# Paged attention: the value pages are issued from ScalarE's program, SyncE's queue keeps the key pages

## The chip, the cores and the metric

The program runs on one core of one Trainium2 chip. The metric is the device time of one execution in microseconds (us). A core has a tensor engine (PE, with weight loads shown apart as PEld), VectorE (DVE), ScalarE (ACT), GpSimd (POOL) and SyncE (SP). Each runs its own program in order and waits on semaphores. 16 DMA engines move data between HBM and SBUF; here SP, ACT and POOL hand them work.

## What is computed

One decoder step of a hybrid trunk, on a prompt of 256 tokens and on 8 samples of 8 tokens, each sample with 1024 past positions in a paged cache. The part that matters here is the attention of the samples:

```python
past_k = cache_k[l][page_table].reshape(dec_b, past_len, ATT_HEADS, HEAD_DIM)
past_v = cache_v[l][page_table].reshape(dec_b, past_len, ATT_HEADS, HEAD_DIM)
...
z = einsum('bqhd,bkhd->bhqk', q, k) * scale + b_h
log_1m = where(causal, log_sigmoid(-z), 0.0)
later = cumsum(log_1m, axis=3, reverse=True) - log_1m
w = where(causal, exp(log_sigmoid(z) + later), 0.0)
out = einsum('bhqk,bkhd->bqhd', w, v)
```

A page holds 128 positions of 8 heads of 128 numbers: 512 KB of float32. A sample has 8 key pages and 8 value pages, so the 8 samples read 64 pages of each.

## The kernel before

The program runs in stages: modulation and the combined projection (to about 629 us), attention (to about 931 us), the state space branch, the merge, and the feed-forward part. All engines' programs are written out by hand; semaphores order them.

The attention stage is one loop over the samples on every engine. Pass `i` has a front, which takes in the keys of sample `i`, and a back, which finishes sample `j = i - 1` and head `j` of the prompt. A first pass has only a front (`attend(0, back=False)`), seven passes have both, a last one only a back (`attend(SB, front=False)`).

- **PE** (L933 to L1053): `flip(p)` (L946) transposes key page `p` of sample `i`, 8 transposes into two PSUM banks. `score(n, m)` (L961) takes two pages with the queries. `turn_scores` (L971) transposes the finished scores `z_rows`; `head_scores` (L980 to L984), `sums` (L991 to L997), `outputs` (L1002 to L1014: weights times the value pages `vpage`, last the new values `vnew`) and `turn_outputs` (L1027) finish sample `j`. Their order in a pass: flip 0, score(j, 3), flip 1, `turn_scores`, `head_scores`, flip 2, score(i, 0), flips 3 and 4, score(i, 1), `sums`, flips 5 and 6, score(i, 2), `outputs`, flip 7, `turn_outputs`.
- **ACT** (L1304 to L1363): `copy_scores` (L1316, PSUM to `z_rows`, which `turn_scores` waits for), `read_page(0)` and `(1)` (L1311, half of each flipped page to `kTp`; DVE copies the other half), `softplus` (L1321 to L1325), `read_page` 2 to 4, `weights` (L1329, L1331), `read_page` 5 and 6, `copy_outputs` (L1335), `read_page(7)`.
- **DVE and POOL** work on scores and masks between these.
- **SP** (L485 to L507) issues all pages. A key page goes into one of three slots (`KSLOTS`), once the page three before it in that slot has been flipped (`k_flipped`). The eight value slots and `vnew` may be overwritten once `outputs` of the sample before is through (`pv_rows`). SP waits for that at page 0 of the pass (L497), issues `vnew`, and then the value pages of sample `j` between the key pages of sample `i`, by the table `values`. Before each page it reads its number from SBUF (`value_load`, L483).

SP also waits for `v_stored` before key page 2 of the first sample, as that slot overlays `vtok`, and for `k_stored` before the value pages, which overlay `kstage`. POOL stores both.

```python
if back and p == 0:
    sp.wait_ge(S["pv_rows"], j + 1)
    sp.dma_start(vnew[:], ...)
if back:
    for n in values[p]:
        sp.dma_start(vpage[n][:], cv[page(j, n)]...)
```

Of the kernel before, what the change touches and what calls it, by code (L numbers as in the profile page):

```python
# [11 lines left out]
ds = bass.ds  # L12
# [4 lines left out]
SB, ST = 8, 8  # L17
# [6 lines left out]
PAGE, PAGES = 128, 8  # L24
# [60 lines left out]
def hybrid_step(nc, x_prompt, x_sample, cache_k, cache_v, state_ssm_re, state_ssm_im, state_conv, page_table,  # L85
# [5 lines left out]
    n_phys = cache_k.shape[1]  # L91
    S = {}

    def sem(name):
        S[name] = nc.alloc_semaphore(name)
        return S[name]
# [4 lines left out]
    def at(name, shape, offset, dtype=F32):  # L101
        return nc.alloc_sbuf_tensor_at(name, shape, dtype, offset=base + offset)
# [24 lines left out]
    pages = at("pages", [1, SB * PAGES], small + 15680, I32)  # L127
# [49 lines left out]
    vpage = [at(f"vpage{i}", [P, AW], r_ring + i * 4096) for i in range(PAGES)]  # L177
# [15 lines left out]
    vnew = at("vnew", [ST, AW], r_small2)  # L193
# [82 lines left out]
    vpage_landed = [sem(f"vpage_landed{i}") for i in range(PAGES)]  # L276
# [52 lines left out]
    def last_in_slot(p):  # L329

        return p - KSLOTS if p >= KSLOTS else max(range(p, PAGES, KSLOTS)) - PAGES
# [93 lines left out]
    def width(sources):  # L425
        return sum(w for _, w in sources)
# [3 lines left out]
    with block:  # L430

        @block.sync
        def _(sp):
# [15 lines left out]
            for a, b in ((0, b_ada), (96, ln1_g), (112, ln1_b)):  # L449
                n = b.shape[1] // P  # L450
                sp.dma_start(pr[a:a + n, 0, :], b[0].rearrange("(r c) -> r c", c=P)).then_inc(lp, 16)
            for a, b in ((0, conv_b), (88, ln2_g), (104, ln2_b), (120, b_glu)):
                n = b.shape[1] // P
# [22 lines left out]
            sp.wait_ge(S["pages_landed"], 16)  # L476
            sp.wait_ge(S["chunk_done"], 2 + GLU)
            ck = cache_k[0].rearrange("n t h d -> n t (h d)")
            cv = cache_v[0].rearrange("n t h d -> n t (h d)")
            vs = v_sample[0].rearrange("b t h d -> b t (h d)")  # L480

            def page(i, p):
                return ds(sp.value_load(pages[0:1, ds(i * PAGES + p, 1)], min_val=0, max_val=n_phys - 1), 1)  # L483

            def attend(i, front=True, back=True):  # L485

                j = i - 1
                values = ((0,), (1,), (2, 3), (4,), (5,), (6, 7), (), ())
                for p in range(PAGES):
                    if front:  # L490
                        here = page(i, p)
                        if not back and p == 2:
                            sp.wait_ge(S["v_stored"], 32)
                        sp.wait_ge(S["k_flipped"], i * PAGES + (last_in_slot(p) + 1 + KSLOTS))
                        sp.dma_start(kpage[p % KSLOTS][:], ck[here].rearrange("n t c -> (n t) c")).then_inc(kpage_landed[p % KSLOTS], 16)
                    if back and p == 0:
                        sp.wait_ge(S["pv_rows"], j + 1)  # L497
                        sp.dma_start(vnew[:], vs[ds(j, 1)].rearrange("b t c -> (b t) c")).then_inc(S["vnew_landed"], 16)
                    if back:
                        for n in values[p]:  # L500
                            sp.dma_start(vpage[n][:], cv[page(j, n)].rearrange("n t c -> (n t) c")).then_inc(vpage_landed[n], 16)

            attend(0, back=False)
            sp.wait_ge(S["k_stored"], 32)
            with sp.Fori(1, SB) as i:
                attend(i)
            attend(SB, front=False)  # L507


            sp.wait_ge(S["s_pv"], SB + 1)  # L510
# [81 lines left out]
            for o, r in ((conv_prompt[0], 0), (conv_sample[0], 2)):  # L592
                n = o.shape[0] * 2
                sp.dma_start(o.rearrange("b i (r c) -> r (b i) c", c=P), rows_t[:, r:r + n, :]).then_inc(S["rows_stored"], 16)
            for n in range(4):
                sp.wait_ge(S["flips_read"], 63 + 3 * n)
                c = slice(n * 512, n * 512 + 512)
# [216 lines left out]
        def _(pe):  # L814
# [3 lines left out]
            def turn(turns, ready=None):  # L818

                for n, (sources, rows, _) in enumerate(turns):  # L820
                    if ready and n in ready:
                        ready[n]()
                    if turned[0] >= 4:
                        pe.wait_ge(S["flips_read"], turned[0] - 3)
                    b, c = bank[4 + turned[0] % 4], 0
                    for src, w in sources:
                        k = src.shape[0]
                        last = t.transpose(b[0:rows, c:c + w], src, ident[0:k, 0:k])  # L828
                        c += w
                    last.then_inc(S["flipped"], 1)  # L830
                    turned[0] += 1
# [332 lines left out]
            for q, nj in enumerate(QUARTERS):  # L1164
                n0 = first_of[f"up{q}"]
                passes(pe, f"up{q}", None, 0, lambda i, _, n0=n0: [products(i, n0, cc, KD, hH, hL, (S["h2_ready"], 0) if cc == 0 and n0 == FFN else None) for cc in range(4)])
                n0 = first_of[f"down{q}"]
                passes(pe, f"down{q}", None, 0, lambda i, _, n0=n0, nj=nj, d=down: [products(i, n0, cc, nj, fH, fL, (S["f_ready"], d + 1) if cc == 0 else None)
                                                                              for cc in range(4)])
                down += nj  # L1170
# [6 lines left out]
        def _(act):  # L1177
# [127 lines left out]
            def attend(i, front=True, back=True):  # L1305
                j = i - 1

                def read_page(p):
                    act.wait_ge(S["k_flipped"], i * PAGES + (p + KSLOTS + 1))
                    act.wait_ge(S["scored"], i * (PAGES // 2) + (p // 2 + 1))  # L1310
                    a.activation(kTp[p % 2][:, 4:8, :].rearrange("p h k -> p (h k)"), bank[1 if p % 2 == 0 else 6][:], ACT.Copy).then_inc(S["kt_act"], 1)  # L1311

                def copy_scores():
                    act.wait_ge(S["scored"], j * (PAGES // 2) + 5)
                    act.wait_ge(S["z_turned"], j + 1)
                    a.activation(z_rows[:], bank[7][:], ACT.Copy).then_inc(S["z_copied"], 1)  # L1316

                def softplus():

                    act.wait_ge(S["s_e_in"], j + 2)  # L1320
                    own.mark(a.activation(se[:], se[:], ACT.Exp))  # L1321
                    act.wait_ge(S["p_exp_in"], j + 1)
                    own.step(a.activation(pe_[:], pe_[:], ACT.Exp))
                    a.activation(pe_[:], pe_[:], ACT.Ln, bias=1.0).then_inc(S["p_ln"], 1)
                    a.activation(se[:], se[:], ACT.Ln, bias=1.0).then_inc(S["s_ln"], 1)  # L1325

                def weights():
                    act.wait_ge(S["p_arg"], j + 1)
                    a.activation(pe_[:], pe_[:], ACT.Exp).then_inc(S["p_w"], 1)  # L1329
                    act.wait_ge(S["s_arg"], j + 1)  # L1330
                    a.activation(se[:], se[:], ACT.Exp).then_inc(S["s_w"], 1)  # L1331

                def copy_outputs():
                    act.wait_ge(S["pv_rows"], j + 2)
                    a.activation(o_rows[:], bank[5][:], ACT.Copy).then_inc(S["o_act"], 1)  # L1335

                if back:
                    copy_scores()
                if front:
                    read_page(0)  # L1340
                    read_page(1)
                if back:
                    softplus()
                if front:
                    read_page(2)
                    read_page(3)
                    read_page(4)
                if back:
                    weights()
                if front:  # L1350
                    read_page(5)
                    read_page(6)
                if back:
                    copy_outputs()
                if front:
                    read_page(7)

            attend(0, back=False)
            with act.Fori(1, SB) as i:
                own.begin(i, 2, first=1)  # L1360
                attend(i)
                own.end(SB - 1)
            attend(SB, front=False)  # L1363


# [743 lines left out]
```

## Time and profile before

| | us |
|---|---|
| runs of the kernel before (3) | 2668.91, 2674.21, 2675.73 |
| their median | 2674.21 |
| the profiled execution's own time | 2669.05 |
| its span, first to last instruction | 2667.4 |
| TensorE's mean granted clock in it | 0.916 of full |

PE is busy for 2311.8 us (87% of the span), DVE for 1458.5, ACT for 926.2 and POOL for 225.8. The 16 DMA engines moved 451.54 MB, 169 GB/s over the span. The two kinds of page transfer (64 each of 512 KB) land 5.6 and 5.8 us after their issue in the median. In the views a line such as L1311 is that of the kernel before; `a <- b` after an idle time names what ended it.

### The profile page before, as it was taken

The page shows a single profiled execution, that of the slowest core. Times are in us where ns is not written, and L with a number is a line of the kernel's source. Part 1 is how long each engine was busy: PE and PEld are TensorE (multiplying, and loading weights), DVE is VectorE, ACT ScalarE, POOL GpSimd, SP SyncE. Part 2 cuts the span into 40 slices and gives each one's busy share as a digit, 9 for nine tenths or more (in the row PEclk, how much of TensorE's full clock was granted, in tenths as well). Part 3 has the DMA queues.
Part 4 walks back from the last instruction along what each step waited for, and adds up shares of the span by engine and source line. Part 5 has one row for each costly group of instructions (what it writes and reads, how often), then busy time and mean ns, then how long its engine had stood idle before and what let it go on. Part 6 is the DMA issues. An engine that isn't in the chain of part 4 may idle for free.

```text
span 2667.4 us, 43491 instructions
## 1 busy us (share of the span) xinstructions
PE 2311.8 (87%) x15405; PEld 2067.2 (77%) x15405; DVE 1458.5 (55%) x1975; ACT 926.2 (35%) x1104; POOL 225.8 (8%) x531
## 2 busy tenths in 40 slices
PE   4565999998777663599999997999999999999997
PEld 2243788886555452499999895999999999999995
DVE  4998666664334344244444546665466546645665
ACT  2323555552333300233333223443233223323323
POOL 0370000001111101100000002000011001000101
PEclk9667999999888856799999998899999999999999
DMA  7545988885666532455555562354655455455441
GB/s 237 194 172 174 286 277 277 279 282 193 239 252 253 185 102 75 135 150 144 155 149 143 149 161 71 111 145 126 169 147 154 119 166 155 116 159 155 137 128 52
DMA packets 579759, 451.54 MB, mean 169 GB/s; under 512 B 15954, under 2 KB 506418, under 8 KB 579362
## 3 DMA queue, kind: packets, MB, share of 16 engines
q1 hardware_dynamic: 569931, 431.44, 53.6%
q0 software_dynamic: 3136, 10.20, 1.1%
q10 hardware_dynamic: 6624, 9.02, 1.1%
q8 instruction: 40, 0.66, 0.1%
q14 instruction: 28, 0.23, 0.0%
HBM read 432.26 MB, written 18.34 MB: 169 GB/s over the span
## 4 chain that ended last, share of the span: by engine, by line
PE 76%; DVE 11%; DMA 4%; issue 3%; ACT 2%; SPq 2%; ACTq 1%; POOL 0%; DVEq 0%; POOLq 0%; PEldq 0%
PE bank L908 16%; PE bank L910 16%; PE bank L909 16%; PE bank L1146 4%; PE bank L1144 4%; PE bank L1145 4%; PE bank L855 2%; PE bank L856 2%; DVE wL L1529 2%; DMA kpage<-in_cache_k 2%; PE bank L1011 1%; PE bank L1082 1%; PE bank L961 1%; PE bank L828 1%; DMA taps_d<-o_s 1%
## 5 line engine op out<-in xcount | busy, mean ns | idle before, releaser
L1529 DVE TENSOR_TENSOR wL<-ring,wH 128x2048 fp32r<-128x2048 f32 (+3 forms) x304 | 625.0, 2064 | 312.5 <-ACT wH L1209 311.7
L1209 ACT ACTIVATE wH<-ring 128x2048 fp32r<-128x2048 f32 (+3 forms) x304 | 509.8, 1687 | 450.8 <-PE bank L910 307.4
L908 PE MATMUL bank<-hH,wH 128*128 128x320 f32 x1920 | 599.1, 312 | 18.3 <-DVE hL L2022 17.3
L910 PE MATMUL bank<-hH,wL 128*128 128x320 f32 x1920 | 596.4, 311 | 0.0
L909 PE MATMUL bank<-hL,wH 128*128 128x320 f32 x1920 | 596.4, 311 | 0.0
L908 PEld LDWEIGHTS bank<-hH,wH 128*128 128x128 f32 x1920 | 362.7, 189 | 28.9 <-issue 14.0
L909 PEld LDWEIGHTS bank<-hL,wH 128*128 128x128 f32 x1920 | 363.4, 189 | 1.5
L910 PEld LDWEIGHTS bank<-hH,wL 128*128 128x128 f32 x1920 | 363.2, 189 | 0.0
L855 PE MATMUL bank<-wH,cHL 128*18 128x512 f32 x384 | 165.2, 430 | 83.7 <-DVE wL L1529 83.6
L908 PE MATMUL bank<-fH,wH 128*128 128x320 f32 x704 | 220.7, 314 | 11.2 <-DVE fL L2055 11.2
L909 PE MATMUL bank<-fL,wH 128*128 128x320 f32 x704 | 219.9, 312 | 0.0
L910 PE MATMUL bank<-fH,wL 128*128 128x320 f32 x704 | 219.9, 312 | 0.0
L1942 DVE TENSOR_TENSOR wL<-ring,wH 128x1024 fp32r<-128x1024 f32 x96 | 117.5, 1225 | 168.2 <-ACT wH L1417 168.2
L856 PE MATMUL bank<-wL,cHL 128*18 128x512 f32 x384 | 164.6, 429 | 0.0
L1144 PE MATMUL bank<-hH,wH 128*128 128x320 f32 x512 | 159.3, 311 | 5.2 <-DVE wL L1942 5.2
L1145 PE MATMUL bank<-hL,wH 128*128 128x320 f32 x512 | 159.2, 311 | 0.0
L1146 PE MATMUL bank<-hH,wL 128*128 128x320 f32 x512 | 159.1, 311 | 0.0
L855 PEld LDWEIGHTS bank<-wH,cHL 128*18 128x18 f32 x384 | 39.9, 104 | 145.4 <-issue 67.7
L1417 ACT ACTIVATE wH<-ring 128x1024 fp32r<-128x1024 f32 x96 | 101.2, 1056 | 145.5 <-PE bank L1146 143.3
L908 PEld LDWEIGHTS bank<-fH,wH 128*128 128x128 f32 x704 | 134.5, 191 | 12.3 <-DVE fL L2055 12.3
L909 PEld LDWEIGHTS bank<-fL,wH 128*128 128x128 f32 x704 | 134.5, 191 | 0.0
L910 PEld LDWEIGHTS bank<-fH,wL 128*128 128x128 f32 x704 | 134.3, 191 | 0.0
(391 smaller groups left out, 3374.0 us busy)
## 6 DMA issues: line engine op xcount, KB each, us to landing
ring<-in_w_ada SPq DMA_DIRECT2D x96, 1024.0 KB, 5.2
ring<-in_w_up SPq DMA_DIRECT2D x88, 1024.0 KB, 5.8
ring<-in_w_in SPq DMA_DIRECT2D x64, 1024.0 KB, 6.6
kpage<-in_cache_k SPq DMA_DIRECT2D x64, 512.0 KB, 5.6
vpage<-in_cache_v SPq DMA_DIRECT2D x64, 512.0 KB, 5.8
ring<-in_w_down SPq DMA_DIRECT2D x32, 768.0 KB, 5.0
ring<-in_w_down SPq DMA_DIRECT2D x32, 640.0 KB, 4.5
ring<-in_w_out SPq DMA_DIRECT2D x16, 1024.0 KB, 5.9
```

What stands on the lines that cost most here:

```text
L855: t.matmul(rows, c, wide(wH[buf])[:, k, :], start=(unit == 0 and k == 0), stop=False)
L856: last = t.matmul(rows, c, wide(wL[buf])[:, k, :], start=False, stop=(unit == UNITS - 1 and k == BLOCK // P - 1))
L908: t.matmul(acc, a[:, k, :], high[:, k, :], start=(k == 0), stop=False)
L909: t.matmul(acc, a[:, k, :], low[:, k, :], start=False, stop=False)
L910: last = t.matmul(acc, b[:, k, :], high[:, k, :], start=False, stop=(k == K - 1))
L1144: t.matmul(acc, a[:, k, :], high[:, k0 + k, :], start=(k0 == 0 and k == 0), stop=False)
L1145: t.matmul(acc, a[:, k, :], low[:, k0 + k, :], start=False, stop=False)
L1146: last = t.matmul(acc, b[:, k, :], high[:, k0 + k, :], start=False, stop=(not more and k == KA - 1))
L1209: a.activation(high[:, front:K, :], ring[cc][:, front:K, :], ACT.Copy).then_inc(S["hi_done"], 1)
L1417: a.activation(piece_buffers(x)[0], ring[cc][:, k0:k0 + KA, :], ACT.Copy).then_inc(S["half_hi" if more else "hi_done"], 1)
L1529: v.tensor_tensor(wL[buf][:, front:K, :], ring[cc][:, front:K, :], wH[buf][:, front:K, :].bitcast(F32), SUB)\
L1942: v.tensor_tensor(low, ring[cc][:, k0:k0 + KA, :], high.bitcast(F32), SUB).then_inc(S["half_split" if more else "split_done"], 1)
```

## The change

SP's program no longer issues `vnew` and the value pages, nor waits for `pv_rows` and `k_stored`; its last, back-only pass is gone. ACT's program gets them: at the end of each front, behind `read_page(7)`, it issues `vnew` and the eight value pages of sample `i`, with a read of the page number before each. So the values of a sample are issued at the end of its own front, one back before they are used. ACT waits for no semaphore there: `copy_outputs`, earlier in the pass, has seen `outputs` of sample `j` done. Ahead of its first pass ACT now waits for the page table, `v_stored` and `k_stored`. The number of transfers and bytes is unchanged.

```diff
             def attend(i, front=True, back=True):

                 j = i - 1
-                values = ((0,), (1,), (2, 3), (4,), (5,), (6, 7), (), ())
                 for p in range(PAGES):
                     if front:
                         here = page(i, p)
...
                         sp.wait_ge(S["k_flipped"], i * PAGES + (last_in_slot(p) + 1 + KSLOTS))
                         sp.dma_start(kpage[p % KSLOTS][:], ck[here].rearrange("n t c -> (n t) c")).then_inc(kpage_landed[p % KSLOTS], 16)
-                    if back and p == 0:
-                        sp.wait_ge(S["pv_rows"], j + 1)
-                        sp.dma_start(vnew[:], vs[ds(j, 1)].rearrange("b t c -> (b t) c")).then_inc(S["vnew_landed"], 16)
-                    if back:
-                        for n in values[p]:
-                            sp.dma_start(vpage[n][:], cv[page(j, n)].rearrange("n t c -> (n t) c")).then_inc(vpage_landed[n], 16)
 
             attend(0, back=False)
-            sp.wait_ge(S["k_stored"], 32)
             with sp.Fori(1, SB) as i:
                 attend(i)
-            attend(SB, front=False)
...
                 if front:
                     read_page(7)
-
+                    act.dma_start(vnew[:], vs[ds(i, 1)].rearrange("b t c -> (b t) c")).then_inc(S["vnew_landed"], 16)
+                    for n in range(PAGES):
+                        where = ds(act.value_load(pages[0:1, ds(i * PAGES + n, 1)], min_val=0, max_val=n_phys - 1), 1)
+                        act.dma_start(vpage[n][:], cv[where].rearrange("n t c -> (n t) c")).then_inc(vpage_landed[n], 16)
+
+            cv = cache_v[0].rearrange("n t h d -> n t (h d)")
+            vs = v_sample[0].rearrange("b t h d -> b t (h d)")
+            act.wait_ge(S["pages_landed"], 16)
+            act.wait_ge(S["v_stored"], 32)
+            act.wait_ge(S["k_stored"], 32)
             attend(0, back=False)
```

ACT's program at the end of a loop pass and the start of what follows, before: the last `kTp` copy, the loop's branch, and (for the last pass) `z_rows` at once.

```order
L1335 ACTIVATE o_rows<-bank 128x512 [waits pv_rows]
L1309 REGISTER_ALU
L1311 ACTIVATE kTp_126<-bank 128x512 [waits scored,k_flipped]
L1359 REGISTER_ALU
L1359 COMPARE_AND_BRANCH
L1316 ACTIVATE z_rows<-bank 128x512 [waits z_turned,scored]
```

The same place of ACT's program after the change, up to the first value page (lines are those of the changed file; L1300 is the `kTp` copy).

```order
L1324 ACTIVATE o_rows<-bank 128x512 [waits pv_rows]
L1298 REGISTER_ALU
L1300 ACTIVATE kTp_126<-bank 128x512 [waits scored,k_flipped]
L1346 ISA
L1346 DMA vnew<-out 8x1024
L1348 ISA
L1348 TENSOR_LOAD pages
L1348 ISA x2
L1349 ISA
L1349 DMA vpage_114<-in_cache_v 128x1024
```

Behind this the last five rows come seven times more, for the other value pages; then follow the branch and, in the next pass, the table load and the copy to `z_rows`.

SP's program in a loop pass before, from the first key page to the second: the wait for `pv_rows` stands between them.

```order
L495 ISA [waits k_flipped]
L495 DMA kpage_122<-in_cache_k 128x1024
L498 ISA [waits pv_rows]
L498 DMA vnew<-out 8x1024
L483 ISA
L483 TENSOR_LOAD pages
L483 ISA x2
L501 ISA
L501 DMA vpage_114<-in_cache_v 128x1024
L483 ISA
```

The same place of SP's program after the change: the second key page follows the first.

```order
L492 ISA [waits k_flipped]
L492 DMA kpage_122<-in_cache_k 128x1024
L481 ISA
L481 TENSOR_LOAD pages
L481 ISA x2
L491 REGISTER_ALU
L492 ISA [waits k_flipped]
L492 DMA kpage_123<-in_cache_k 128x1024
```

Nine issues and eight reads of page numbers have left SP's pass for ACT's; the order on PE, DVE and POOL is the same.

## Rows read from the trace of the kernel before

**Rows 1.** The page's chain that ended last: shares of the span by engine.
```profile
PE 76%; DVE 11%; DMA 4%; issue 3%; ACT 2%; SPq 2%; ACTq 1%; POOL 0%; DVEq 0%; POOLq 0%; PEldq 0%
```

**Rows 2.** Stretches (us): busy and count by engine, clock, DMA share, GB/s.
```profile
625.00:945.00 320.00, 237.52 (x2337) 165.38 (x2335) 122.90 (x246) 103.59 (x154) 42.48 (x131) 0.85 0.63 230
705.00:713.50 8.50, 6.03 (x72) 4.83 (x70) 4.58 (x8) 4.67 (x8) 0.00 (x0) 0.81 1.02 409
```

**Rows 3.** Waits, 662 to 912 us: total us, times, longest; SP's are of the whole span.
```profile
SPq L498 <- PE bank L1014: 52.9, 7, 12.8
...
PE bank L946 <- DMA kpage<-in_cache_k: 32.7, 13, 4.2
```

**Rows 4.** Timeline of SP's queue, a pass and the last pass: start, us, line, transfer.
```profile
731.73 0.33 SPq L498 DMA_DIRECT2D vnew<-out  x1
733.10 0.35 SPq L501 DMA_DIRECT2D vpage<-in_cache_v  x1
734.38 0.34 SPq L495 DMA_DIRECT2D kpage<-in_cache_k  x1
...
737.91 1.51 SPq L501 DMA_DIRECT2D vpage<-in_cache_v  x2
...
902.83 8.05 SPq L501 DMA_DIRECT2D vpage<-in_cache_v  x8
```

**Rows 5.** Timeline of PE and ACT around the boundary at 731 us.
```profile
731.48 1.09 PE L946 MATMUL bank<-ident,kpage 128*128 128x128 f32 x8
...
732.60 0.60 ACT L1311 ACTIVATE kTp<-bank 128x512 f32<-128x512 f32 x1 [0.42 <-PE bank L946]
...
733.22 1.28 ACT L1316 ACT_TABLE_LOAD   x1
...
735.37 0.60 ACT L1316 ACTIVATE z_rows<-bank 128x512 f32<-128x512 f32 x1 [0.86 <-PE bank L961]
739.02 1.30 PE L946 MATMUL bank<-ident,kpage 128*128 128x128 f32 x5 [3.73 <-DMA kpage<-in_cache_k]
...
740.75 1.06 PE L971 MATMUL bank<-ident,z_rows 128*128 128x128 f32 x4
...
764.66 1.09 PE L946 MATMUL bank<-ident,kpage 128*128 128x128 f32 x8
```

**Rows 6.** Timeline of PE: flip 7 (L946) and turn_scores (L971), first and last passes.
```profile
670.39 0.77 PE L971 MATMUL bank<-ident,z_rows 128*128 128x128 f32 x4
...
695.43 1.09 PE L946 MATMUL bank<-ident,kpage 128*128 128x128 f32 x8
...
704.66 1.06 PE L971 MATMUL bank<-ident,z_rows 128*128 128x128 f32 x4
...
841.75 1.06 PE L971 MATMUL bank<-ident,z_rows 128*128 128x128 f32 x4
...
868.28 1.09 PE L946 MATMUL bank<-ident,kpage 128*128 128x128 f32 x8
```

**Rows 7.** Timeline of PE around the last boundary (901 us).
```profile
901.40 1.09 PE L946 MATMUL bank<-ident,kpage 128*128 128x128 f32 x8
...
905.16 0.63 PE L971 MATMUL bank<-ident,z_rows 128*128 128x128 f32 x4 [0.81 <-ACT z_rows L1316]
```

**Rows 8.** Timeline of the first pass: ACT's last copy, PE's third flip.
```profile
650.68 1.97 PE L946 MATMUL bank<-ident,kpage 128*128 128x128 f32 x8 [7.12 <-DMA kpage<-in_cache_k]
...
661.95 0.60 ACT L1311 ACTIVATE kTp<-bank 128x512 f32<-128x512 f32 x1 [0.34 <-PE bank L946]
```

**Rows 9.** L483 on SP, the page number's read: ns min/median/max, first and last start.
```profile
L483 SPq TENSOR_LOAD <-pages x128: 262/269/1055, 628.8 to 909.8; - x128
```

**Rows 10.** Timeline of ACT's own queue, two stores in a row in the projection stage.
```profile
155.80 0.37 ACTq L1269 DMA_DIRECT2D w_d<-w1s  x1
156.19 0.46 ACTq L1270 DMA_DIRECT2D taps_d<-o_s  x1
```

**Rows 11.** Timeline of POOL: the second and last store of kstage.
```profile
642.56 0.53 POOL L680 DMA_DIRECT2D out<-kstage  x1
```

More of the change, by code:

```diff
@@ L478, in _ @@
             ck = cache_k[0].rearrange("n t h d -> n t (h d)")
-            cv = cache_v[0].rearrange("n t h d -> n t (h d)")
-            vs = v_sample[0].rearrange("b t h d -> b t (h d)")
             def page(i, p):
```

## The prediction

> **What bounds the kernel now.** First the chain that ended last: 76% of it is PE, 4% DMA, 2% SP's queue [rows 1]. Most of PE's share lies in stages that the change doesn't touch, so the question is one stage, attention, from 625 to 945 us: there PE is busy for 237.5 of 320 us at a clock of 0.85, and the DMA engines are busy 63% of the time [rows 2]. Nothing is saturated over the whole stage; the loop is a ring of waits. Its length is read at flip 7, the first PE work behind `outputs`: 695.43 and, six passes on, 901.40 [rows 6, 7], so (901.40 - 695.43) / 6 = 34.33 us a pass.
>
> I cut a pass in two. *Head*: flip 7 to the start of `turn_scores` (L971). At the second boundary that is 740.75 - 731.48 = 9.27 us [rows 5], at the first 704.66 - 695.43 = 9.23 [rows 6]; I take 9.3. In it PE stands 3.73 us for a key page [rows 5], the largest part of the 32.7 us that it waits for key pages in 13 places [rows 3]. The reason is SP: its program stops at `pv_rows` (52.9 us in 7 waits [rows 3]), although key page 1's slot is already free, and then issues `vnew`, value page 0 and only then key page 1, at 731.73, 733.10 and 734.38 [rows 4]. *Tail*: `turn_scores` to the next flip 7. It is a chain over PE, DVE and ACT (scores, exponential, logarithm, sums, weights, outputs) and has two sizes: 764.66 - 740.75 = 23.91 [rows 5], and 731.48 - 704.66 = 26.82 or 868.28 - 841.75 = 26.53 [rows 5, 6]. The passes take turns. I lay the difference to PE's granted clock, an assumption (the stage has 0.85 on average [rows 2]). The mean tail is 34.33 - 9.3 = 25.0.
>
> **What goes.** SP's 17 issues of a pass become 8. Key pages 0 and 1 of the next sample are then issued while `outputs` runs, and PE's wait of 3.73 us before flip 1 goes: flip 1 would end near +4.9 us instead of +8.6. This is the whole gain there is, some 3.7 us for each of 7 passes. It counts only if `z_rows` is there by then, since `turn_scores` needs both. Before, `z_rows` is copied from 735.37 to 735.97, at +4.5 [rows 5], so it was ready long before flip 1. Key 3 and later keys wait less too, but PE then meets ACT's copies.
>
> **What comes.** ACT now issues `vnew` and eight pages between `read_page(7)` and `copy_scores`. No semaphore holds it there, but its program is in order, so everything behind them waits: the table load and `z_rows`, hence `turn_scores`, then `read_page(0)` and `(1)`, hence flips 2 and 3. Cost of the block, from SP's rows for the same instructions [rows 4]: `vnew` to the first value page 733.10 - 731.73 = 1.37; page to page 1.51 - 0.34 = 1.17, take 1.18, seven times; the last issue 0.34. Sum 1.37 + 8.26 + 0.34 = 9.97 us. That ACT pays the same is an assumption, as no row shows ACT reading a register from SBUF. From below: one read of 0.27 [rows 9] and one issue of 0.34 give 0.61 a page. An ACT issue alone follows the previous one by 156.19 - 155.80 = 0.39, and takes 0.37 to 0.46 against SP's 0.34 [rows 10, 4]. From above: SP's longest read is 1.055 instead of 0.269 [rows 9], 1.96 a page. I take SP's step, since it is the same sequence of instructions.
>
> ACT starts `read_page(7)` at 732.60, +1.12 [rows 5]; I start the block at +1.2. It ends at +11.2. Behind it come the table load, 1.28, which hid in a wait before, the copy, 0.60 [rows 5], and 0.1 for the handover to PE, an estimate (ACT starts 0.03 behind the modelled end of flip 7, 732.57 [rows 5]). `turn_scores` then starts at +13.2 instead of +9.3: **3.9 us later** a pass. PE is done with flip 1 at +4.9 and idles for some 8 us.
>
> The tail doesn't shrink: its chain starts with `turn_scores` and its keys are there before as after. I take its long size, 26.5, since PE comes out of a longer idle stretch; that is +1.5 a pass and the softest term. Loop: (13.2 + 26.5) - 34.33 = 5.4, times 6 = **32.2 us**.
>
> First boundary: ACT's last copy of the first pass starts at 661.95 [rows 8]. Block from 662.05, with constant addresses a page takes (8.05 - 0.34) / 7 = 1.10 [rows 4]: 1.37 + 7.70 + 0.34 = 9.4, then 1.28 + 0.60 + 0.1: `turn_scores` at 673.4 instead of 670.39, +3.1; tail 26.5 instead of 695.43 - 670.39 = 25.0, +1.5. **4.6 us.** [rows 6]
>
> Last boundary: no flip 1 and no key to wait for, so before, `turn_scores` comes 905.16 - 901.40 = 3.76 behind flip 7 [rows 7]. Now the block of sample 7 stands here too: 1.2 + 9.97 + 0.60 + 0.1 = 11.9, without the table load, which that pass doesn't have. **8.2 us**, all on the path, since nothing else runs.
>
> ACT's new waits at the start cost nothing: `kstage`'s last store is issued at 642.56 [rows 11] and by the 5.8 us of a page's landing is in near 648.4, while PE waits for key page 2 until 650.68 [rows 8] and needs ACT's first copies only then. If that cover went, it would be a microsecond or two, once. The value pages, issued by +11, are needed at about +34.
>
> Traffic: nine value transfers and key pages 2 to 4 share the engines from +2 to +14. At 409 GB/s [rows 2] 11 pages of 0.52 MB take 14 us, and PE needs key page 2 only behind `turn_scores` at +13. So keys don't bind while ACT does.
>
> **Sum:** 32.2 + 4.6 + 8.2 = 45 us, 1.7%. On the profiled execution's 2669.05 that is 2714; the median of the runs, 2674.2, is 5 us above it, and I forecast on the median: **2719 us**.
>
> **Rivals.**
>
> *ACT issues cheaply.* With a step of c us a page and the tail as it is (25.0), the sum is about 56c - 31 us (7 such steps at 8 boundaries; at c = 1.18 it is 35, the 10 to 45 being the longer tails): it is negative below c = 0.56. At c = 0.39, the distance of two ACT issues [rows 10], and `vnew` as cheap (another -8), it comes to -17: 2657 us. For it: stores on ACT's queue do follow each other so. Against it: a read alone takes 0.27 and has to come back before its issue. Chance 0.09.
>
> *The issues don't matter.* If ACT's block ended near PE's flip 1 (a step of some 0.5 to 0.6), the gain at the heads and the loss at the last boundary cancel: 2674 us, within 0.3%. Chance 0.09. The Trainium skill (DMA: Bandwidth & Descriptors, Issuing engines are not separate DMA queues) says that DMAs of all issuing engines run on the same 16 DMA engines and that another issuer "will only save the time on the sequencer", which is usually small; by that rule the move is worth nothing either way and the time stays at 2674. The trace agrees with the first half (409 GB/s in the crowded stretch) and not with "small": SP's step of 1.18 us is about what 512 KB take at that rate, 1.28.
>
> *ACT issues dearer than SP.* Each read at 0.50 instead of 0.27 adds 0.23 x 8 x 8 = 15 us; each issue at 0.46 instead of 0.34 adds 0.12 x 72 = 9. Both: 2743; reads near SP's longest would give 50 more, 2769. Chance of more than 2745: 0.12. The Trainium skill (DMA: Bandwidth & Descriptors, Latency and other measured facts) gives a floor of about 600 ns for a tensor_load; at 0.33 more a read the estimate would be 2740. The rows show 269 ns on SP.
>
> *The forecast,* ACT's block in the head: 0.70.
>
> **How the numbers follow.** Its range: with the tail's short size instead of the long one in all 7 tails, -18, 2701; with the step at 0.61, 0.57 x 56 = -32, 2687, of which I take three quarters; upwards 15 to 26 for dearer reads and issues. 2693 to 2745 leaves out the cheap rivals and the far end of the dear one. Slower by over 0.3% (8 us, about what a measurement of this kernel can tell from no change): 0.82; within: 0.09; faster: 0.09.
>
> **What would show it.** Right: ACT's queue with nine issues in about 10 us behind each `read_page(7)`; `z_rows` copied near +12.5; PE's largest wait in the stage for `z_rows`, about 8 us each, in 8 places; no key wait before flip 1; a loop pass near 39.7 us; attention's end at 976 instead of 931 us; later stages unchanged. Wrong: a step on ACT far from 1.18; ACT's copy ahead of the end of its issues; PE waiting for key pages 2 to 4; tails near 24.

## The result, and the profile after

| | before | after |
|---|---|---|
| median of the runs, us | 2673.24 (4 runs) | 2706.14 (4 runs, 2695.58 to 2713.99) |
| profiled execution, us | 2669.05 | 2705.78 |
| its span, us | 2667.4 | 2704.1 |
| mean granted clock | 0.916 | 0.912 |

The changed kernel takes 1.0119 times as long (95% interval 1.0083 to 1.0155), 33 us more. The forecast was 2719 us, 45 us more. One run of all that follow, of the first kernel of experiment 5, took 4555 us, and no trace shows why; its interval leaves it out.

The chain that ended last, by engine, on the page of the kernel after. Against [rows 1] the queue of ACT ("ACTq") has gone from 1% to 3%, and "issue", time in which an engine waited for nothing that the profile shows, has gone from 3% to 4%.

```profile
PE 76%; DVE 11%; issue 4%; ACTq 3%; DMA 3%; ACT 2%; SPq 1%; POOL 0%; DVEq 0%; POOLq 0%; PEldq 0%
```

The attention stage of the kernel after, by stretches (columns as in [rows 2]). It is longer and moves the same bytes, so PE's share of it and the rate fall.

```profile
625.00:970.00 345.00, 231.68 (x2314) 159.75 (x2312) 119.82 (x229) 101.85 (x152) 39.48 (x119) 0.84 0.57 207
```

The timeline of PE, ACT and ACT's queue at the first boundary of a loop pass, kernel after (L935 flips, L950 scores, L960 `turn_scores`; L1324 `copy_outputs`, L1300 `read_page`, L1305 `copy_scores`; L1346 and L1349 the issues). It answers to [rows 5].

```profile
701.18 1.09 PE L935 MATMUL bank<-ident,kpage 128*128 128x128 f32 x8
...
702.31 0.60 ACT L1300 ACTIVATE kTp<-bank 128x512 f32<-128x512 f32 x1 [0.41 <-PE bank L935]
702.44 0.55 ACTq L1346 DMA_DIRECT2D vnew<-out  x1
...
703.96 8.17 ACTq L1349 DMA_DIRECT2D vpage<-in_cache_v  x8
706.50 1.06 PE L935 MATMUL bank<-ident,kpage 128*128 128x128 f32 x8 [1.50 <-DMA kpage<-in_cache_k]
712.66 1.28 ACT L1305 ACT_TABLE_LOAD   x1 [9.76 <-issue]
713.96 0.60 ACT L1305 ACTIVATE z_rows<-bank 128x512 f32<-128x512 f32 x1
...
714.70 1.09 PE L960 MATMUL bank<-ident,z_rows 128*128 128x128 f32 x4 [7.14 <-ACT z_rows L1305]
```

Read it downwards: nine issues from 702.44 to 712.13, 9.7 us; only then the table load, the copy, and `turn_scores` at 714.70, 13.52 us behind flip 7 where it was 9.27. PE had flipped key page 1 by 707.6 and then stood for 7.14 us. The 9.76 us in front of the table load are put down to "issue", since no semaphore is waited for: ACT's own program was in the way.

The same over the stage, waits between 662 and 940 us of the kernel after (total us, times, longest). PE's wait for `z_rows` stands in place of most of its wait for key pages, 32.7 us in 13 places before [rows 3].

```profile
ACT L1305 <- issue: 67.1, 7, 9.8
...
PE bank L960 <- ACT z_rows L1305: 48.9, 7, 7.5
...
PE bank L935 <- DMA kpage<-in_cache_k: 11.0, 8, 1.7
```

What the moved instructions cost on ACT, one line's instructions each (ns min/median/max, first and last start), with the value pages' time from issue to landing:

```profile
L1348 ACTq TENSOR_LOAD <-pages x64: 273/278/494, 664.8 to 939.4; - x64
```

```profile
L1349 ACTq DMA_DIRECT2D vpage<-in_cache_v x64: 344/345/393, 665.7 to 940.1; - x64
...
DMA to landing us min/median/max: 3.5/9.7/11.1
```

A read takes 0.278 us (0.269 on SP [rows 9]) and an issue 0.345 (0.34 [rows 4]). The value pages, issued as a burst, land after 9.7 us instead of 5.8, which delays nobody: PE wants them at 734.00, 30 us after the first issue and 22 after the last.

**Where the time went.** From PE's first flip to SP's first issue of the next stage (`h0raw`) it was 641.62 to 931.00, 289.4 us; it is 644.01 to 968.07, 324.1 us, 34.7 more. (The stages ahead, whose code is the same, ended 2.4 us later and those behind took 0.4 less; over all the runs here that first flip lies between 639.2 and 645.6.) I split the 34.7 as the prediction does. Head: end of `outputs`, 0.07 us behind flip 7's start, to `turn_scores`. Tail: from there to the next end of `outputs`.

| | before, us | after, us | difference | forecast |
|---|---|---|---|---|
| to the first `turn_scores` | 28.8 | 31.7 | +3.0 | +3.1 |
| first tail | 25.1 | 25.5 | +0.4 | +1.5 |
| six loop heads | 8.6 to 9.3, sum 54.8 | 13.4 each, sum 80.4 | +25.6 | +23.4 |
| six loop tails | 23.7 to 26.9, sum 151.2 | 23.9 to 26.8, sum 148.0 | -3.2 | +8.8 |
| last head | 3.7 | 11.8 | +8.1 | +8.2 |
| last tail, to `h0raw` | 25.8 | 26.7 | +0.8 | 0 |

### The profile page after: what moved, and what is told of

Its sections match the earlier page's. It is cut to its first block, busy times and chain, and to the rows that moved or that the text cites. A ratio compares the mean times of both kernels' runs of the same rounds, so it can differ in the third digit from the quotient of the medians.

```text
span 2704.1 us, 43496 instructions
## 1 busy us (share of the span) xinstructions
PE 2311.0 (85%) x15405; PEld 2064.3 (76%) x15405; DVE 1460.3 (54%) x1975; ACT 925.6 (34%) x1105; POOL 226.2 (8%) x531
## 4 chain that ended last, share of the span: by engine, by line
PE 76%; DVE 11%; issue 4%; ACTq 3%; DMA 3%; ACT 2%; SPq 1%; POOL 0%; DVEq 0%; POOLq 0%; PEldq 0%
PE bank L897 16%; PE bank L899 16%; PE bank L898 16%; PE bank L1133 4%; PE bank L1134 4%; PE bank L1135 4%; PE bank L844 2%; PE bank L845 2%; DVE wL L1527 2%; ACTq L1348 1%; PE bank L1000 1%; PE bank L1071 1%; ACTq L1349 1%; DMA taps_d<-o_s 1%; PE bank L935 1%
```

## The experiments

Stage below is the span from PE's first flip to `h0raw`. For runs without an interval it is the stage that is compared, since the rest of the program scatters by several us from run to run.

### 1. Does the length of ScalarE's block set the head?

Without the reads of page numbers (value page `n` is always page `n` of the pool, so the samples' output is another one):

```diff
-                        where = ds(act.value_load(pages[0:1, ds(i * PAGES + n, 1)], min_val=0, max_val=n_phys - 1), 1)
-                        act.dma_start(vpage[n][:], cv[where].rearrange("n t c -> (n t) c"))...
+                        act.dma_start(vpage[n][:], cv[n])...
```

> The changed kernel without the reads of page numbers on ScalarE: value page n is always page n of the pool, so the output of the samples' attention is another one; transfers and bytes are the same and come faster one after the other. Theory (ScalarE's in-order block of reads and issues sets turn_scores): the block shrinks from 9.7 us to about 1.5 + 8 x 0.42 = 4.9 us, turn_scores comes about 8.3 us behind flip 7 instead of 13.4, in all about 5 us at each of 8 boundaries, 2706 - 40 = 2666 us. Rival (the burst of value pages on the shared DMA engines holds back the key pages): the burst is denser, so key waits grow and the time stays at 2706 us or rises.

Measured: 2663.65 us (10 runs), 0.9983 of the kernel before (0.997 to 0.9996); stage 287.2 us instead of 324.1 (289.4 before). The timeline of ACT's queue and the two that wait:

```profile
696.37 0.33 ACTq L1346 DMA_DIRECT2D vnew<-out  x1
696.73 4.51 ACTq L1348 DMA_DIRECT2D vpage<-in_cache_v  x8
...
703.04 0.60 ACT L1305 ACTIVATE z_rows<-bank 128x512 f32<-128x512 f32 x1
...
703.78 1.08 PE L960 MATMUL bank<-ident,z_rows 128*128 128x128 f32 x4 [2.00 <-ACT z_rows L1305]
```

The block is 4.9 us, and the head 8.2 to 8.6: shorter by the 5 us by which the block is. The eight pages are issued in half the time, 4.5 us instead of 8.2. The transfers feel it: in the median value pages land 10.8 us after their issue instead of 9.7 and key pages 6.5 instead of 4.0, and PE waits 12.0 us for key pages in 8 places instead of 11.0 (662 to 940 us). Denser traffic did not keep the head from shrinking by the block's 5 us. This is the prediction's first rival made real: with a step of (4.51 - 0.34) / 7 = 0.60 us a page the time is 0.2% under that of before; the rival's break-even was 0.56.

The other way, each number read twice:

```diff
+                        act.value_load(pages[0:1, ds(i * PAGES + n, 1)], min_val=0, max_val=n_phys - 1)
                         where = ds(act.value_load(pages[0:1, ds(i * PAGES + n, 1)], min_val=0, max_val=n_phys - 1), 1)
```

> The changed kernel with each page number read twice on ScalarE before its value page is issued; the transfers are the same and come more slowly. Theory: a read with its register work costs 1.12 - 0.40 = 0.7 us, 8 a pass, so heads grow from 13.4 to about 19 us, in all 8 x 5.7 = 46 us: 2752 us. Rival (contention): the burst is thinned out, so no change or a gain.

Measured: 2737.28 us, one run; stage 360.9 us, 36.8 more than the changed kernel's. Heads 17.8 us, 4.4 more: a second read costs 0.55 us, not the 0.7 that I had taken. The direction and the mechanism hold, the size was 20% off. The burst was spread over more time here, and the value pages landed after 6.5 us instead of 9.7; that brought nothing.

### 2. Is it the block or the traffic?

The block kept (as two reads a page, no issue), the traffic taken away from the second pass on. PE waits for the first sample's values alone, and the other samples use them:

```diff
+                    if not back:
+                        act.dma_start(vnew[:], ...)
...
+                        if back:
+                            act.value_load(pages[0:1, ds(i * PAGES + n, 1)], min_val=0, max_val=n_phys - 1)
+                        else:
+                            act.dma_start(vpage[n][:], ...)
```

> The changed kernel with values transferred for the first sample alone (the others use the first one's), while ScalarE still reads the eight page numbers in each pass, each twice, in place of the issues. It keeps a block on ScalarE and takes the traffic away. Theory (the in-order block): heads of about 1.2 + 8 x 1.5 + 1.9 = 15 us, as long as or longer than the changed kernel's 13.4, with no value page in flight; stage some 10 us longer than the changed kernel's. Rival (contention of value pages with key pages): heads near 6, as without values at all.

Measured: 2702.59 us, one run; stage 320.9 us, 3.2 less than the changed kernel's and not 10 more. Heads 12.7 us and not 15, again because a read beside a read costs 0.55; but with no value page in flight the head is within 0.7 us of the changed kernel's, and these 0.7 us are the block's own: the idle time put down to "issue" fell from 9.76 to 9.06. The tails are 23.9 in four of six and 26.8 in two. Timeline, first boundary:

```profile
702.21 1.09 PE L935 MATMUL bank<-ident,kpage 128*128 128x128 f32 x8
...
707.20 1.06 PE L935 MATMUL bank<-ident,kpage 128*128 128x128 f32 x8 [1.14 <-DMA kpage<-in_cache_k]
713.00 1.28 ACT L1305 ACT_TABLE_LOAD   x1 [9.06 <-issue]
...
715.03 1.09 PE L960 MATMUL bank<-ident,z_rows 128*128 128x128 f32 x4 [6.77 <-ACT z_rows L1305]
```

Flip 1 still waits for its key page, here 1.14 us instead of 1.50, and 1.09 instead of 1.44 on average over the six boundaries. So the value burst costs flip 1 some 0.4 us, behind which ACT binds anyway. Key page 1 is issued ahead of the burst. Key pages 2 and 3, issued 1.2 and 2.4 us later, are held back more: at this boundary they land 7.1 and 8.2 us after their issue in the changed kernel and 4.6 each in this run. They are still in by 710.7 and 713.1 there, ahead of `turn_scores` at 714.70, and PE wants them behind it. Contention is there, but it is not the cause.

Neither block nor traffic (the samples use the first one's values again):

```diff
+                    if not back:
+                        act.dma_start(vnew[:], ...)
-                    for n in range(PAGES):
+                    for n in range(PAGES if not back else 0):
```

> The changed kernel with values loaded for the first sample alone (the other samples use the first one's values): neither issues nor traffic from the second pass on. What the stage would be worth with keys alone. Theory: turn_scores is then set by flip 1, whose key page can only be issued behind flip 7: about 6.5 us behind it, pass 6.5 + 24 = 30.5 us, seven passes and the last boundary together 7 x 7 + 8 = 57 us less than the changed kernel, 2649 us. Rival (long idle of PE makes the tail long through the clock): tails stay between 24 and 27 in the same mix.

Measured: 2645.62 us, one run; stage 266.3 us. Heads 5.7 to 5.9, passes 29.0 to 31.4. This is what SP's relief is worth when nothing is put in its way: 3.4 us a head against before. The traffic is gone here too, but experiments 4 and 5 come to heads of 5.8 to 6.2 us with it. The tails still vary, from 23.2 to 25.7 us.

### 3. The last boundary alone

The last sample's values issued by SP again, ACT's last loop pass without the block:

```diff
+            sp.wait_ge(S["pv_rows"], SB)
+            sp.dma_start(vnew[:], ...)
+            for n in range(PAGES):
+                sp.dma_start(vpage[n][:], ...[page(SB - 1, n)]...)
...
-            with act.Fori(1, SB) as i:
+            with act.Fori(1, SB - 1) as i:
...
+            attend(SB - 1, issue=False)
```

> The changed kernel with the last sample's values issued by SyncE again (its last pass has no keys). Theory (ScalarE's block): only the last boundary changes, from 11.8 us to 3.7 us between outputs and turn_scores, stage shorter by 8 us, the passes of the loop stay at 37.3 to 40.2 us. Rival (contention): nothing to collide with at the last boundary in either form, so no change there.

Measured: 2692.32 us, one run; stage 313.0 us, 11.1 less, where 8 were expected. The last head goes from 11.8 to 3.7, as expected, and the last tail is 2.5 us shorter too (22.35 instead of 24.81). Five heads of the loop stay at 13.4 to 13.7. The sixth is 11.84, which I had not expected: ACT's pass behind it stands outside its loop now, and there the trace has no table load between the block (to 902.35) and the copy.

```profile
902.59 0.60 ACT L1309 ACTIVATE z_rows<-bank 128x512 f32<-128x512 f32 x1 [9.45 <-issue]
```

So the table load's 1.28 us is a term of the long heads by itself, as the forecast had it.

### 4. Issues on ScalarE, elsewhere

Values of sample j in the next pass, in pieces where ACT waits:

```diff
                 if front:
                     read_page(0)
+                values(-1)
+                if front:
                     read_page(1)
+                values(0, 1, 2)
                 if back:
                     softplus()
                 if front:
                     read_page(2)
                     read_page(3)
+                values(3, 4, 5)
+                if front:
                     read_page(4)
+                values(6)
                 if back:
                     weights()
                 if front:
                     read_page(5)
+                values(7)
+                if front:
                     read_page(6)
```

(`values(-1)` issues `vnew`; the last sample's stay with SP.)

> Values still issued by ScalarE, but in the next pass and in pieces, where the trace shows ScalarE waiting: vnew behind read_page(0), three pages behind read_page(1), three behind read_page(3), one behind read_page(4), one behind read_page(5); the last sample's by SyncE. Theory (what costs is where the block stands, not that ScalarE issues): heads near 6.5 us, tails 24 to 26, pass 31 to 33 us, last boundary 3.7: 2706 - 7 x 5.5 - 8 = about 2660 us, below the kernel before. Rival (issuing from ScalarE costs as much wherever it stands, or value traffic beside keys costs): heads shorter but tails longer by 5 us or more, time near 2700 us.

Measured: 2668.47 us (10 runs), 1.0001 of before (0.999 to 1.0012). I expected 2660. The heads are 5.7 to 5.8, but the loop's tails 27.2 to 28.6. The timeline says why:

```profile
724.16 0.35 ACTq L1309 DMA_DIRECT2D vpage<-in_cache_v  x1
...
729.85 5.05 PE L1004 MATMUL bank<-vpage,se 128*32 128x512 f32 x32 [3.34 <-DMA vpage<-in_cache_v]
```

The last value page is issued at 724.16, only 2.4 us before `outputs` is ready for it (729.85 - 3.34 = 726.51), and `outputs` waits 3.34 us; over the stage it is 18.1 us in seven waits. The head's gain went into a new wait at the tail's end. With the pages earlier:

```diff
-                values(-1)
+                values(-1, 0)
...
-                values(0, 1, 2)
+                values(1, 2, 3)
...
-                values(3, 4, 5)
+                values(4, 5, 6, 7)
...
-                values(6)
...
-                values(7)
```

> The spread form on ScalarE with the last value pages earlier: vnew and page 0 behind read_page(0), pages 1 to 3 behind read_page(1), 4 to 7 behind read_page(3). Theory: in the spread form outputs waited 3.3 us a pass for page 7, issued 5.5 us before it was wanted; that wait goes, at most 1 us comes back by a delayed read_page(4): heads 5.8, tails about 25.5, 7 x 2.8 = 20 us less than the spread form, 2648 us. Rival (issues on ScalarE cost their length anywhere): tails stay at 28.

Measured: 2646.97 us (4 runs), 0.9913 of before (0.9883 to 0.9943). Heads 5.8, tails 23.7 to 25.9 in the loop; `outputs` waits for value pages in two passes only:

```profile
PE bank L1004 <- DMA vpage<-in_cache_v: 1.2, 2, 0.7
```

So the same reads and issues (of seven samples out of eight) that cost 33 us as a block on ACT cost next to nothing where ACT waits: the stage is 265.7 us, and 266.3 without any value page from the second pass on.

### 5. Nothing on ScalarE, another order on SyncE

```diff
-                for p in range(PAGES):
+                both = front and back
+                values = {2: (), 0: (), 1: (0, 1), 3: (2,), 4: (3, 4), 5: (5, 6, 7)} if both else dict(enumerate(values))
+                for p in (2, 0, 1, 3, 4, 5, 6, 7) if both else range(PAGES):
...
-                    if back and p == 0:
+                    if back and p == (1 if both else 0):
                         sp.wait_ge(S["pv_rows"], j + 1)
```

> The kernel before with another order of SyncE's issues in a pass and nothing on ScalarE: key pages 2, 0 and 1 of the next sample first, then the wait for pv_rows, vnew and the value pages between the later keys. Theory (before, PE waited 3.7 us before flip 1 for SyncE's place in line, not for the DMA engines): heads 5.8 us instead of 9.3, tails 24 to 27, 7 x 3.4 = 24 us less, 2668 - 24 = 2644 us. Rival (with 17 issues a pass SyncE or the DMA engines are the limit anyway): keys 3 to 5 come later by what key 1 gains, tails grow by 3 us, 2668 us.

Measured: 2644.44 us (6 runs), 0.9904 of before (0.9878 to 0.993), the fastest kernel of the study beside the last spread form, whose interval overlaps. Heads 5.9 to 6.2, tails 24.1 to 24.9, passes 30.0 to 30.8; stage 262.2 us. SP's queue at a boundary, against [rows 4]: key page 1 goes out 0.2 us behind flip 7 (693.26 to 694.35), ahead of `vnew`, where it was behind `vnew` and a value page.

```profile
694.53 0.34 SPq L497 DMA_DIRECT2D kpage<-in_cache_k  x1
695.07 0.34 SPq L500 DMA_DIRECT2D vnew<-out  x1
696.45 1.53 SPq L503 DMA_DIRECT2D vpage<-in_cache_v  x2
```

Flip 1 waits 1.2 to 1.5 us for its page instead of 3.7 to 4.2, and it takes 1.06 us instead of the 1.30 to 1.94 of the kernel before, where it met the low clock. Before, then, SP was not short of time; what cost was the order in its queue.

One step further, flip 7 ahead of `outputs`, so that key page 1 can be issued during it:

```diff
-                if back:
-                    outputs()
                 if front:
                     flip(7)
                 if back:
+                    outputs()
                     turn_outputs()
...
-                if back:
-                    copy_outputs()
                 if front:
                     read_page(7)
+                if back:
+                    copy_outputs()
```

> SyncE's new order, and flip 7 ahead of outputs on PE (with read_page(7) ahead of copy_outputs on ScalarE), so that key page 1 is issued while outputs runs. Theory (flip 1 still waits 1.4 us for key page 1, which can't be issued before flip 7): this wait goes, flip 7's 1 us moves from head to tail: head 4.3 to 4.9 us from the end of outputs, tail about 25.6, pass 29.5 instead of 30.6, 7 to 10 us less than with the new order alone, 2636 us. Rival (something else than keys is then last, or the keys only wait at flip 3 instead): pass stays at 30.6, 2644 us.

Measured: 2654.61 us (7 runs), 0.995 of before (0.9935 to 0.9966); slower than the order alone. The wait of flip 1 for its key page did go; the time did not, so the theory fell. PE now reaches `turn_outputs` straight behind `outputs` and waits 0.79 us for ACT's copy, which flip 7 used to cover, and in four of the six passes the low clock comes in behind that; here the next score and flip 1 run at half the pace (granted clock 0.57 from 698 to 702 us):

```profile
696.35 1.03 PE L1029 MATMUL bank<-o_sel,o_rows 128*128 128x16 f32 x8 [0.79 <-ACT o_rows L1336]
...
698.24 1.83 PE L963 MATMUL bank<-kTp,q_cols 128*32 128x128 f32 x32
...
700.00 1.96 PE L948 MATMUL bank<-ident,kpage 128*128 128x128 f32 x8
```

Passes are 31.1 to 32.9 us. The head is 4.6 us, as hoped, in two passes and 6.2 in four; the loop's tails are 26.2 on average, 1.7 more than with the order alone, of which flip 7 is 1.1.

### 6. What makes a tail long?

The kernel before and the one after, the 5 us of `sums` in a long and in a short tail (columns as in [rows 2], the clock third from the end). Before, long and short:

```profile
717.40:722.40 5.00, 5.00 (x14) 2.51 (x11) 1.80 (x3) 2.40 (x3) 0.32 (x1) 0.55 0.38 150
752.60:757.60 5.00, 4.95 (x34) 3.18 (x26) 3.47 (x7) 3.07 (x5) 0.53 (x2) 1.00 0.53 211
```

After, short and long:

```profile
726.50:731.50 5.00, 4.94 (x34) 3.18 (x26) 3.47 (x7) 3.08 (x5) 1.14 (x4) 1.00 0.21 77
802.10:807.10 5.00, 5.00 (x15) 2.56 (x12) 1.80 (x3) 2.40 (x3) 0.32 (x1) 0.57 0.03 13
```

Long tails have `sums` at a granted clock of 0.55 to 0.57, near the 1.2 GHz level, short ones at 1.00, 2.4 GHz; 14 or 15 matmuls fit into the 5 us instead of 34. The tail's sizes are those of the clock. I had taken the long idle stretch of PE in the new head as a reason for the low level there, and tested it by filling the stretch with transposes of the identity:

```diff
+                if back and front:
+                    for n in range(48):
+                        t.transpose(bank[5][:, (n % 4) * P:(n % 4 + 1) * P], ident[:], ident[:])
                 if back:
                     turn_scores()
```

> The changed kernel with 48 more transposes of the identity into a free PSUM bank between flip 1 and turn_scores of each loop pass: PE works for some 6.5 of the 8 us in which it waits for ScalarE. Heads stay at 13.4 us. The question is the tail, 23.9 us in four and 25.5 to 26.8 us in two of the changed kernel's loop passes. Theory (idle time of PE ahead of the sums is what lets its clock fall in them): the fall goes, all tails near 23.9, 5 us less. Rival (the clock falls whatever PE does there, or falls for its work): tails long as often as before or more often, up to 15 us more.

Measured: 2709.90 us, one run; stage 327.2 us, 3.1 more. Heads 13.4 to 13.8, and the fill runs in the wait, at a clock of 1.00:

```profile
707.13 5.40 PE L1028 MATMUL bank<-ident 128*128 128x128 f32 x48
...
714.44 0.63 PE L960 MATMUL bank<-ident,z_rows 128*128 128x128 f32 x4 [1.90 <-ACT z_rows L1308]
```

Stretches of the changed kernel (first) and the filled one (second and third), columns as above:

```profile
711.00:721.00 10.00, 6.30 (x62) 5.33 (x64) 2.75 (x5) 4.47 (x7) 0.00 (x0) 0.50 0.98 390
...
708.00:715.00 7.00, 5.10 (x46) 4.72 (x44) 0.02 (x1) 2.59 (x4) 0.00 (x0) 1.00 0.99 397
...
725.70:729.00 3.30, 3.30 (x31) 2.09 (x23) 0.69 (x1) 1.88 (x2) 1.48 (x5) 0.50 0.39 142
```

The loop's tails are 23.1 to 26.1, sum 149.2 against 148.0, not all near 23.9. The tail's first steps got faster (`turn_scores` 0.63 us instead of 1.09), but the products L981 of `sums` took 1.46 to 1.65 us, at or near the pace of the low level, in five passes of six, where they had in two (0.91 in the others). So filling the idle time ahead, with this work and in this one run, did not make the tails short; it moved the low stretch to a later place. In the changed kernel the low level begins in PE's idle stretch, 3.4 to 6.1 us ahead of `turn_scores`, and ends 3.4 to 6.6 us behind it in all six loop passes; in four of them `sums` then runs at 1.00, in two the level falls again there. In the filled kernel it begins 0.7 to 10.2 us behind `turn_scores`.

Nor does the mean tail follow the length of the head, over the six profiled kernels with this order of work on PE: 24.5 us at heads of 5.8 (no values), 25.4 at 8.4 (constant pages), 25.2 at 9.1 (before), 24.9 at 12.7 (no traffic), 24.7 at 13.4 (changed), 25.2 at 17.8 (double read). What decides whether the low level meets `sums` stays open.

## Why the prediction was right, and where it was off

**The mechanism, right.** ACT's block stands in the head, between `read_page(7)` and `copy_scores`, and its length comes through to `turn_scores`: shown by halving it (heads -5.0), lengthening it (+4.4) and keeping it without traffic (-0.7), each within 0.2 us of the block's own change.

**Its size, right by a few tenths.** SP's step stood in for ACT's: 9.97 us forecast, 9.7 measured (a page 1.12 us instead of 1.18, `vnew` dearer by 0.15). `turn_scores` at +13.2 forecast, +13.5 measured; the table load, which hid in a wait before, was in the sum and is in the trace. The six heads and the first and last boundary were forecast at 34.7 us together and came to 36.7. The rival of dearer issues is out, by 278 and 345 ns. The rivals of cheap issues describe a kernel whose step is 0.6 us and less, as experiment 1 showed.

**The tail, the term that failed.** I took its long size, 26.5 us, in all seven tails, for 10 us more. The loop's tails measured 23.9 in four passes and 25.5 and 26.8 in two: 148.0 us against 151.2 before. The seven tails were forecast 10.3 us longer and came 2.8 shorter, 13.1 us under the forecast; the heads came 2.0 over it and the last tail 0.8, which makes 34.7 of 45. The prediction called this term the softest and gave the reason, "PE comes out of a longer idle stretch". The low level does come in that stretch, but in four passes of six it has ended before `sums`, where a tail gets its length; and the filled kernel and the heads of 5.8 to 17.8 us speak against the reason. With the mean tail in its place the sum was 35 us; that the trace has 34.7 is in part luck, since +2.0, -2.8 and +0.8 cancel.

**Key page 1, a wrong reading.** "Key page 1's slot is already free" is false. Pages 1, 4 and 7 share slot 1, so key page 1 of the next sample waits for flip 7. After the change it was issued behind flip 7 and flip 1 waited 1.50 us for it; it ended at +6.4 and not at +4.9. The end of flip 1 before was misread too: the row in [rows 5] has five of its eight transposes, and in whole it ran at the low clock to 740.96, +9.5 and not +8.6.

```profile
739.02 1.94 PE L946 MATMUL bank<-ident,kpage 128*128 128x128 f32 x8 [3.73 <-DMA kpage<-in_cache_k]
```

What SP's relief can bring is 3.4 us a pass (heads of 5.8 without values) and not 3.7, about 2.7 of it by the shorter wait and 0.7 by a faster flip 1. Neither reading did harm to the sum, since ACT binds there. The lower bound is off by 2 us: three quarters of 32 below 2719 is 2695.

**The signs it named.** Nine issues in 9.7 us came, and `z_rows` became PE's wait (7.0 us each in seven places). "No key wait before flip 1" did not: it waits 1.05 to 1.66 us. Passes took 38.1 us on average and not 39.7, and attention ended at 968 and not 976. One of the signs of being wrong came true, tails near 24 us, in four passes of six.

**The covers held.** ACT's new wait at the start ended with `kstage`'s store at 650.98 and its two copies at 652.07; PE's third flip started at 652.43, with its key page. The cover was 0.4 us thick, thinner than the 2 us forecast. Timeline of ACT and PE in the first pass, kernel after, against [rows 8]:

```profile
650.98 1.09 ACT L1300 ACTIVATE kTp<-bank 128x512 f32<-128x512 f32 x2 [19.39 <-DMA out<-kstage]
...
652.43 1.97 PE L935 MATMUL bank<-ident,kpage 128*128 128x128 f32 x8 [6.48 <-DMA kpage<-in_cache_k]
```

**The rule weighed.** The Trainium skill (DMA: Bandwidth & Descriptors, Issuing engines are not separate DMA queues) says that another issuer saves only the issuing sequencer's time, "usually small relative to the DMA itself". The runs agree that it is the issuing that counts and not the bandwidth. Small beside the landing time it is, 1.12 us a page against 9.7. But that is not the measure here: the 9.7 us a pass that the sequencer spends on eight numbers and nine issues decide the kernel's time when they stand in a compute engine's program at a place where others wait for it. The floor of about 600 ns for a tensor_load (the Trainium skill, DMA: Bandwidth & Descriptors, Latency and other measured facts) doesn't show: 278 ns on ACT.

## What to carry to other kernels

Issues on a compute engine's queue have no wait of their own, yet they are work on that engine's path: price them by their length (here 1.1 us for a page with its number's read, 0.6 without the read) and ask which instruction stands behind them and who waits for it. The same issues in places where the engine waits anyway cost nearly nothing, as long as the last of them still lands in time. Before a queue is relieved, look at its order: here the gain that the move was after, 1%, lay in issuing one key page ahead of the values in the same queue.

## What the runs showed of the hardware

- A page number's read and the issue behind it cost the same on ScalarE's queue as on SyncE's, 1.12 against 1.18 us; a second read directly behind a first costs 0.55 us.
- A burst of eight pages of 512 KB at 1.1 us each lengthens their landing from 5.8 to 9.7 us; at 1.66 us each it is 6.5. A key page issued just ahead of the burst lands some 0.4 us later than without it, the two issued beside it 2.5 and 3.6 us later at the boundary shown.
- Within one stage TensorE is granted 1.2 or 2.4 GHz by turns, and a tail is up to 3 us longer where the low level meets `sums` (26.8 against 23.9). Keeping PE busy in the idle stretch of 7 us ahead kept that stretch at 1.00 but didn't keep the low level from `sums`.
